# First head's norm tiles transposed by SBUF-to-SBUF DMAs in place of TensorE and ScalarE

**Profiler page.** One profiled execution on the slowest core, in us unless ns is written; L12 is line 12 of the kernel. 1 busy time (PEld: TensorE's weight loads), 2 busy tenths in 40 slices (PEclk: granted clock), 3 DMA queues, 4 the chain that ended last, 5 costly groups with the idle time before them and its releaser, 6 DMA issues.

```text
span 1934.6 us, 44943 instructions; the slowest of 8 cores (1927.4 to 1934.6 us)
## 1 busy us (share of the span) xinstructions
PE 1778.7 (92%) x15069; PEld 1135.8 (59%) x15232; DVE 1105.9 (57%) x2476; ACT 1030.6 (53%) x2012; POOL 435.2 (22%) x662
## 2 busy tenths in 40 slices
PE   4678999989999989989899898999998999999999
PEld 3457767757678577577686684444444444444444
DVE  3767877778788687677787782111154333333111
ACT  5987777778778777787787782111143111111000
POOL 3432222213223213123222232333131111110000
PEclk9989999999999999999999998999999999999999
DMA  9402212113125023022122225332195775430332
GB/s 251 146 23 59 55 23 64 41 32 71 25 48 79 2 61 66 15 61 52 32 55 42 45 58 82 44 44 27 18 267 147 95 85 53 42 33 12 109 114 104
DMA packets 138685, 129.66 MB, mean 67 GB/s; under 512 B 70528, under 2 KB 111584, under 8 KB 138464
## 3 DMA queue, kind: packets, MB, share of 16 engines
q0 software_dynamic: 79472, 42.48, 17.4%
q1 hardware_dynamic: 58992, 84.30, 15.2%
HBM read 152.19 MB, written 17.02 MB: 87 GB/s over the span
## 4 chain that ended last, share of the span: by engine, by line
PE 72%; DVE 8%; issue 8%; ACT 6%; POOL 3%; DMA 2%; DVEq 0%; ACTq 0%; SPq 0%; another core or an unknown queue 0%; POOLq 0%
PE ps L1438 8%; PE ps L1419 8%; PE ps L1414 8%; PE ps L471 5%; PE ps L496 5%; PE ps L611 4%; PE ps L551 4%; PE ps L665 4%; PE ps L1241 3%; PE ps L1237 3%; PE ps L1250 3%; PE ps L1245 3%; PE ps L477 2%; PE ps L520 2%; PE ps L680 2%
## 5 line engine op out<-in xcount | busy, mean ns | idle before, releaser
L741 ACT ACTIVATE arena<-ps 128x512 bf16<-128x512 f32 (+1 forms) x560 | 307.6, 590 | 52.1 <-PE ps L524 45.6
L551 PE MATMUL ps<-arena 128*128 128x129 bf16 x2240 | 219.6, 222 | 12.3 <-DVE arena L899 9.9
L551 PEld LDWEIGHTS ps<-arena 128*128 128x128 bf16 x2240 | 168.7, 99 | 34.8 <-issue 19.9
L1448 ACT ACTIVATE arena<-ps 128x512 f32<-128x512 f32 x88 | 52.4, 597 | 247.5 <-PE ps L1414 247.5
L899 DVE TENSOR_TENSOR arena<-arena 128x1024 bf16<-128x1024 bf16 x216 | 166.1, 769 | 17.6 <-ACT arena L741 15.9
L520 PE MATMUL ps<-arena 128*128 128x256 bf16 x576 | 156.7, 274 | 20.9 <-ACT arena L741 8.9
L1414 PE MATMUL ps<-hT,arena 128*128 128x512 bf16 x692 | 166.6, 381 | 4.0 <-DVE ohgT L1459 3.3
L1109 POOL TENSOR_SCALAR arena<-arena 128x128 bf16<-128x128 f32 x256 | 110.9, 449 | 258.2 <-DVE arena L996 225.9
L1419 PE MATMUL ps<-hT,arena 128*128 128x512 bf16 x688 | 164.8, 379 | 0.8
L1114 POOL TENSOR_TENSOR arena<-arena 128x512 f32<-128x512 f32 x64 | 93.4, 1460 | 244.3 <-DVE arena L1015 238.5
L1455 DVE SCALAR_TENSOR_TENSOR arena<-arena,ps 128x512 f32<-128x512 f32 x88 | 60.5, 688 | 153.5 <-ACT arena L1448 153.5
(11 more groups left out here) (187 smaller groups left out, 3497.7 us busy)
## 6 DMA issues: line engine op xcount, KB each, us to landing
arena<-mask_d SPq DMA_DIRECT2D x216, 128.0 KB, 3.2
arena<-w_in POOLq DMA_DIRECT2D x72, 256.0 KB, 6.4
attT<-x_seq SPq DMA_DIRECT2D x16, 512.0 KB, 6.6
ohgT<-x_seq SPq DMA_DIRECT2D x16, 512.0 KB, 7.4
hT<-x_seq SPq DMA_DIRECT2D x16, 512.0 KB, 10.2
out<-hT SPq DMA_DIRECT2D x16, 512.0 KB, 8.9
hT<-out SPq DMA_DIRECT2D x32, 256.0 KB, 2.8
out<-hT SPq DMA_DIRECT2D x32, 256.0 KB, 2.0
```

What stands on the lines that cost most here:

```text
L551: mm = pe.matmul(O[:, qi * 130:qi * 130 + 129], P[:, c:c + 128], Vaug[:, 2 * n + r_, 0:129], start=(n == 0 and r_ == 0 and qi == 0), stop= ...
L741: act.activation(out=PT[u % 6][:, 0:w], in_=PS[RB[("u", u)]][:, 0:w], func=AF.Exp).then_inc(S["a_exp"], 1)
```

**Starting point.**

- time, median of 3 runs: 1977.49 us (1950.65 to 2174.3)
- profiled execution, time: 1936.18 us
- its span: 1934.6 us (cores 1927.4 to 1934.6)
- PE busy: 1778.7 us, 92%
- DVE busy: 1105.9 us, 57%
- ACT busy: 1030.6 us, 53%
- POOL busy: 435.2 us, 22%
- DMA: 129.66 MB, mean 67 GB/s

**Task.**

```python
def reference(x, ...):
    h = rmsnorm(x, attn_norm_g[l])
    proj = h @ w_in[l]
    hq, hf, hi, hg, aq, ak, av, gl = jnp.split(proj, IN_SPLITS, axis=-1)
    y_hg = hgrn2_mix(hq, hf, hi, hg, lb_all[l], hg_out_norm_g[l]) @ w_branch_hg[l]
    # aq, ak normed by head; block-sparse attention over own block and top 3 past blocks
    att = moba_attention(qh, kh, vh, rel_bias_table)
    y_at = att.transpose(0, 2, 1, 3).reshape(B, S, AT_WIDTH) @ w_branch_attn[l]
    gates = jax.nn.sigmoid(gl.reshape(B, S, N_BRANCH, D))
    merged = gates[:, :, 0, :] * y_hg + gates[:, :, 1, :] * y_at
    x = x + merged @ w_out[l]
    h2 = rmsnorm(x, ffn_norm_g[l])
    return x + (jax.nn.silu(h2 @ w_ffn_gate[l]) * (h2 @ w_ffn_up[l])) @ w_ffn_down[l]
```

**Change tried.** The norm tile is written by VectorE to one of eight bf16 buffers (before four), and SyncE issues a transposing DMA from it straight into `hT`, each buffer with its own semaphore. TensorE's transposes, their places in the PSUM ring and ScalarE's copies are gone. SyncE issues the load of tile ti + 8 behind the transpose of tile ti; the loads of tiles 4 to 7 are issued by ScalarE. `C_N` goes from 2.2 to 1.2, which moves the norm items in the table. Waits for `n_hT` become waits on four of the eight semaphores (`hT_group`).

```diff
--- before.py
+++ after.py
@@ -60,7 +60,7 @@
 T_OH = 40
 T_KM = 21
 T_A = 23
-C_N = 2.2
+C_N = 1.2
 QS = float(DH ** -0.5)
 LNQS = float(math.log(QS))
 
@@ -104,11 +104,11 @@
...
@@ -183,8 +183,9 @@
     junk = ar.alloc([128, D], BF16)
     ssq = ar.alloc([128, 32], F32)
     rstd1 = ar.alloc([128, 32], F32)
-    ar = Arena(ohgT[:].rearrange("p h t -> p (h t)").bitcast(F32)[:, 4 * D:8 * D], 4 * D)
+    ar = Arena(ohgT[:].rearrange("p h t -> p (h t)").bitcast(F32)[:, 2 * D:8 * D], 6 * D)
     xt += [ar.alloc([128, D], F32) for _ in range(4)]
+    xn += [ar.alloc([128, D], BF16) for _ in range(4)]
 
 
     ar = Arena(arena_t, ARENA_WORDS)
@@ -388,9 +389,8 @@
     users, FOUR = [], set()
     for h_, kind, x_ in ITEMS:
         if kind == "n":
-            if x_ >= LAG:
-                users.append(("n", x_ - LAG))
-        elif kind == "u":
+            continue
+        if kind == "u":
             users.append(("u", 72 * h_ + x_))
             if x_ in TR_AT:
                 users.append(("tr", 8 * h_ + TR_AT[x_]))
@@ -432,6 +432,11 @@
         return k if s_ == t % NSLOT and 0 <= k < 64 else -1
 
 
+    def hT_group(pe, k):
+
+        for ti in range(4 * k, 4 * k + 4):
+            pe.wait_ge(S[f"n_hT{ti % 8}"], 16 * (ti // 8 + 1))
+
     def pe_attn(pe):
         def ring(kind, i):
 
@@ -445,19 +450,9 @@
                     pe.wait_ge(S["a_att"], i0 + 1)
                 elif k0 == "mt":
                     pe.wait_ge(S["g_mT"], i0 + 1)
-                elif k0 == "n":
-                    pe.wait_ge(S["n_hT"], i0 + 1)
                 else:
                     pe.wait_ge(S["a_exp"], i0 + 1)
             return RB[(kind, i)]
-
-        def norm_tr(ti):
-            bank = ring("n", ti)
-            pe.wait_ge(S["n_xn"], ti + 1)
-            for kt in range(8):
-                t = pe.transpose(out=psb(bank)[:, kt * 128:(kt + 1) * 128],
-                                 in_=xn[ti % 4][:, kt * 128:(kt + 1) * 128], identity=ident[:])
-            t.then_inc(S["n_tr"], 1)
 
         def kq_job(h, x):
             kind, i = JOBS[x]
@@ -466,7 +461,7 @@
                 if i == 0:
                     pe.wait_ge(S["wk_in"], 16 * (h + 1))
                 if h == 0:
-                    pe.wait_ge(S["n_hT"], 4 * i + 4)
+                    hT_group(pe, i)
                 for kt in range(8):
                     mm = pe.matmul(PS[bank][:], Wk[:, kt, :], hT[:, kt, i * 512:(i + 1) * 512], start=(kt == 0),
                                    stop=(kt == 7))
@@ -563,10 +558,7 @@
 
         pe.wait_ge(S["const"], 5)
         for (h, kind, x), pend in zip(ITEMS, PEND):
-            if kind == "n":
-                if x >= LAG:
-                    norm_tr(x - LAG)
-            elif kind == "u":
+            if kind == "u":
                 qk(h, x)
                 for u in pv_units(x):
                     pv(h, u)
@@ -574,7 +566,7 @@
                     tr(8 * h + TR_AT[x])
                 if x in MASK_TR:
                     masks(h, MASK_TR[x])
-            else:
+            elif kind != "n":
                 if kind == "v":
                     v_job(h, x)
                 else:
@@ -604,7 +596,7 @@
                 if G == 0:
                     pe.wait_ge(S["wf_in"], 16 * (h + 1))
                 if h == 0:
-                    pe.wait_ge(S["n_hT"], 4 * k + 4)
+                    hT_group(pe, k)
                 if k >= 1:
                     pe.wait_ge(S["h_vt"], k)
             for kt in (2 * i, 2 * i + 1):
@@ -717,14 +709,11 @@
 
         for (h, kind, x), pend in zip(ITEMS, PEND):
             if kind == "n":
-                if x >= LAG:
-                    ti = x - LAG
-                    act.wait_ge(S["n_tr"], ti + 1)
-                    act.activation(out=hT[:, :, ti * 128:(ti + 1) * 128],
-                                   in_=psb(RB[("n", ti)])[:, 0:1024].rearrange("p (k t) -> p k t", k=8),
-                                   func=AF.Copy).then_inc(S["n_hT"], 1)
                 if x < 32:
                     act.wait_ge(S[f"x_in{x % 8}"], 16 * (x // 8 + 1))
+                    if x < 4:
+                        act.dma_start(out=xt[x + 4], in_=x_seq[(x + 4) * 128:(x + 5) * 128, :]).then_inc(
+                            S[f"x_in{x + 4}"], 16)
                     if x >= 1:
                         act.wait_ge(S["n_sq"], x)
                     act.activation(out=junk, in_=xt[x % 8], func=AF.Square,
@@ -840,9 +829,9 @@
     def dve_attn(dve):
         def norm_xn(ti):
             dve.wait_ge(S["n_rstd"], ti + 1)
-            if ti >= 4:
-                dve.wait_ge(S["n_tr"], ti - 3)
-            dve.scalar_tensor_tensor(out=xn[ti % 4], in0=xt[ti % 8], scalar=rstd1[:, ti:ti + 1], in1=gB,
+            if ti >= 8:
+                dve.wait_ge(S[f"n_hT{ti % 8}"], 16 * (ti // 8))
+            dve.scalar_tensor_tensor(out=xn[ti % 8], in0=xt[ti % 8], scalar=rstd1[:, ti:ti + 1], in1=gB,
                                      op0=ALU.mult, op1=ALU.mult).then_inc(S["n_xn"], 1)
 
         def knorm(h, x):
@@ -1183,8 +1172,6 @@
 
     def sp_main(sp):
         def x_tile(ti):
-            if ti >= 8:
-                sp.wait_ge(S["n_xn"], ti - 7)
             sp.dma_start(out=xt[ti % 8], in_=x_seq[ti * 128:(ti + 1) * 128, :]).then_inc(S[f"x_in{ti % 8}"], 16)
 
         x_tile(0)
@@ -1192,11 +1179,13 @@
         for ti in range(1, 4):
             x_tile(ti)
         sp.dma_start(out=cst, in_=cst_in).then_inc(S["c_in"], 16)
-        for ti in range(4, 6):
-            x_tile(ti)
-        for ti in range(6, 32):
-            x_tile(ti)
-            if ti == 7:
+        for ti in range(32):
+            sp.wait_ge(S["n_xn"], ti + 1)
+            sp.dma_start(out=hT[:, :, ti * 128:(ti + 1) * 128], in_=xn[ti % 8], transpose=True).then_inc(
+                S[f"n_hT{ti % 8}"], 16)
+            if ti + 8 < 32:
+                x_tile(ti + 8)
+            if ti == 3:
                 sp.dma_start(out=Btf, in_=btab_in[0].rearrange("p a b -> p (a b)")).then_inc(S["bt_in"], 16)
         for h in range(H):
             if h + 1 < H:
```

More of the change, by code:

```diff
@@ L106 @@
     "h_m1 h_nk h_ns h_o h_oh h_qe h_qg h_rl h_rs h_s1 h_s2 h_s3 h_sg h_sm h_sn h_sq h_st h_te h_v h_vt "
-    "h_z h_zl km kmf kq_ln kq_mm kq_ones kq_out kq_rs kq_sq m_ma m_mb m_mg m_mm m_th mk_out n_hT n_rstd "
-    "n_sq n_tr n_var n_xn o_hT o_mm o_rstd o_sq o_tr o_var o_x1 o_xn v_mm v_out wf_in wg2_in wi_in wk_in "
+    "h_z h_zl km kmf kq_ln kq_mm kq_ones kq_out kq_rs kq_sq m_ma m_mb m_mg m_mm m_th mk_out n_rstd "
+    "n_sq n_var n_xn o_hT o_mm o_rstd o_sq o_tr o_var o_x1 o_xn v_mm v_out wf_in wg2_in wi_in wk_in "
     "wo_in wq2_in wq_in wv_in fg_in0 fg_in1 fg_in2 fg_in3 fu_in0 fu_in1 fu_in2 fu_in3 mk_in0 mk_in1 "
     "mk_in2 mk_in3 mk_in4 mk_in5 o_st0 o_st1 x1_st0 x1_st1 x1_st2 x1r_in0 x1r_in1 x_in0 x_in1 x_in2 x_in3 "
-    "x_in4 x_in5 x_in6 x_in7 xres_in0 xres_in1 xres_in2 "
[1 row of a table added]
 ).split()
```

**Effect.** The kernel now needs 0.58% more time.

The changed kernel takes 1963.58 us (median of 20 runs, 1949.02 to 2204.49) against 1961.42 us of the kernel before in the same comparison; the ratio is 1.0058, 95% interval [1.0038, 1.0079]. It is slower by 0.6%, about 11 us, where 12 us less had been forecast.

The account below looks back on a forecast made before the run. ScalarE was taken to bound the norm-tile stage, with VectorE next. 16 us won minus about 4 us given back at the start made 12 us less, from 1950.65 to 1938 us, range 1908 to 2000.

Parts of the forecast that it names:

- 12 us less: Whole kernel: net of 16 us won in the norm-tile stage and about 4 us given back at the start.
- 16 us from relieving ScalarE: Norm-tile stage, first 4 of 66 passes: 20 us possible over 110 us, 16 taken because the tile-to-tile chain stays.
- VectorE as the next bound: From 50 to 120 us: VectorE keeps its 52.07 us of work, needing 57 us instead of 70.
- the density that the forecast built on: From 50 to 120 us: VectorE would fill its time as densely as ScalarE did before, 0.91.
- The term for the start: At the start, DMA engines full and loads in one line with the transposes: about 4 us given back.
- the landing times that it used: Start of the kernel: a 512 KB load takes 6.6 to 7.4 us to land, behind the 4 us given back.
- The feared case: Norm-tile stage: each transposing DMA holds the line 8 us, kernel about 2090 us; slower by over 2% had 0.27.

**Why the forecast of 12 us less was wrong.**

**Main cause.** The kernel became 0.6% slower because its first recurrence product came 24.6 us later, at 49.0 us where it had been 24.4 (medians of the cores). It needs four transposed tiles, and their four transposing DMAs go through SyncE one behind the other between 11 and 45 us, while x and weight loads fill the DMA engines (share 1.0 to 1.2). Their issue alone held SyncE for 28.1 us, against 4.9 us for four later ones at 1.23 us each. Before, TensorE and ScalarE had made the same four tiles by 24.4 us without any DMA. With only these four tiles put back on TensorE and ScalarE, the first product was back at 26.1 us and the undisturbed cores took 1925.8 us, where the changed kernel's took 1944.6 and those before 1930.2.

**Right: what the removal is worth, with its size taken too high.** The forecast was 16 us from relieving ScalarE of 32.5 us of copies, with VectorE as the next bound. With products, copies and DMAs all left out, and so the transposition, the undisturbed cores took 1917.3 us, 12.9 us less than before. VectorE did become the fullest engine, but at 57.10 of 70 us, a density of 0.82; the density that the forecast built on was 0.91, which ScalarE had before. Of VectorE's idle 12.90 us in that stretch, 8.7 were waits for the factor that GpSimd makes for each tile.

**Wrong: the step that failed.** The term for the start was put at "about 4 us" given back, from the 6.6 to 7.4 us that a 512 KB load takes to land. It was 24.6 us. The forecast did read the DMA share of 0.94 from 10 to 50 us, but the landing times that it used are medians over quiet stretches too: in the first 50 us of the kernel before, the same loads took 14.0 and 15.3 us. What it missed besides is that the four tiles go one behind the other, the second to fourth each behind a load that is not needed yet, and that the transposing DMA then holds the issuing engine and not only itself. The parts, measured one at a time by the first product: with the loads of tiles 8 to 11 behind the fourth transpose it came 5.1 us earlier; with tiles 4 to 7 loaded by SyncE at the front again, 8.5 us; with plain DMAs of the same bytes, 10.1 us; with loads 8 to 11 and five weight loads held, 17.2 us. The parts overlap and do not add up to 24.6 us.

The move of four loads to ScalarE thus has a price that the forecast left out. Undoing it alone brings the undisturbed cores from 1944.6 to 1934.2 us; the ratio falls to 1.002 [0.9986, 1.0055], whose interval overlaps that of the changed kernel, so the cores and the first product carry this reading. It is a price only together with the DMAs behind it: with the move kept and no transposing DMA at all, the first product came at 23.6 us and tile 7 at 34.4, as early as before the change (24.4 and 34.3).

The Trainium skill, DMA: Bandwidth & Descriptors, section Issuing engines are not separate DMA queues, says that transfers started by different engines run on the same 16 DMA engines and interleave. The trace agrees: on ScalarE's queue the four loads took 15.3 us to land, no less than the 14.0 and 15.3 us of the loads that SyncE issued in the first 50 us of the kernel before.

**Right: the transposing DMA does not bound the stage behind the start.** The feared case was 8 us of the line per tile. From 60 to 140 us the DMAs landed in about 4 us and came as fast as the tiles did: tiles 7 to 31 took 81.2 us, against 80.0 with no DMAs and 90.9 before. Other traffic was light there: the DMA share of that stretch was 0.31 before the change, and the transposing DMAs took it to 0.97.

The Trainium skill, Advanced Engine Details and Errata, section X-Bar Transpose (TRN2), states that "TRN2 transpose DMAs are as fast as regular DMAs". This case comes near it for landing in the quiet stretch (medians of 3.7 to 4.9 us on the eight cores against 3.0 to 3.9 for plain ones, 60 to 140 us), and not for the issue, 1.23 us against 0.61, nor for the start, a first product at 49.0 us against 38.9.

**The sum.** Undisturbed cores: 12.9 us won by the removal, 8.5 us between no DMAs and a kernel with 28 of them and the first four tiles on TensorE and ScalarE (1925.8 against 1917.3), 18.8 us for making those four tiles by DMA too (1944.6 against 1925.8): 14.4 us more. The timed ratio gives 11 us.

**Open.** Why a transposing DMA holds its issuer longer than a plain one at the start was not isolated. The traces narrow it down: its 256 B packets took 47 ns each from 11 to 50 us and 28 ns from 60 to 120 us (medians of the cores' means), those of the plain DMAs 19 ns in both, and with five weight loads held the transposing ones took 30 ns at the start. The 12.9 us of the removal come from a run that takes away TensorE's products and ScalarE's copies at once and keeps the new table of norm items (`C_N` of 1.2); no run separates the three. No run combined TensorE for the first tiles with the loads of 4 to 7 on SyncE.

**What to carry to other kernels.**

Price a new DMA by the stretch in which it is issued: the share of the DMA engines there, what stands ahead of it in its issuer's line, and which product waits for it. A DMA in place of an engine's work pays where the DMA engines idle (tiles 7 to 31 in 81 us in place of 91 us here) and costs where the first loads still run. Look for the first consumer: four tiles of 32 undid the gain of all. Even with those four back on TensorE the gain is small: 4.4 us by the undisturbed cores, and a timed ratio of 0.9992 [0.9953, 1.0032], which is no gain clear of the noise. Take a landing time from the stretch in question and not from the whole execution.

**What the runs showed of the hardware.**

The issue of a transposing DMA of 256 KB takes SyncE 1.23 us in the quiet case, twice the 0.61 us of a plain one, and up to 21.6 us at the start (core 3 of the changed kernel), at a DMA share above 1. With plain DMAs of 256 B pieces in their place their own issue took 0.6 us, but an x load behind them held SyncE for 11.22 us. Full DMA engines without such DMAs held no x load up: at a share of 0.99 to 1.05 the x loads of the kernel before took at most 1.71 us to issue. The packets of the transposing DMAs, 256 B each, took 47 ns in the crowded start and 28 ns later; those of the plain ones took 19 ns in both.

In the same kernel and execution, cores differed by a stretch of the granted clock. Windows of the changed kernel, core 4 and core 2:

```profile
160.00:340.00 180.00, 172.38 (x1724) 130.84 (x1721) 128.66 (x335) 126.67 (x253) 38.29 (x62) 0.81 0.26 43
```
```profile
160.00:340.00 180.00, 168.67 (x1934) 131.62 (x1933) 138.24 (x350) 137.05 (x280) 46.33 (x72) 0.97 0.25 50
```

0.81 lies between the two levels of 1.2 and 2.4 GHz (0.5 and 1.0). In this stretch of 180 us, of which 161 ran at 0.81, TensorE ended 1724 products where the other core did 1934. From recurrence group 5 to group 12 core 4 took 133.0 us and core 2 118.4. In the 35 us before that stretch began (140 to 175 us), TensorE was busy 27.10 us on core 4 and 30.45 us on core 2. Such cores occur in the kernel before too: 24 of 200 in 25 of its executions, with a median span of 1946.3 us against 1930.2 us of the others. In 14 executions of the changed kernel they were 26 of 112, and in 8 with only the loads of tiles 8 to 11 moved behind the fourth transposing DMA 2 of 64; nothing here ties them to the change.
